# Two-group diffusion backbone on eight cores: the Fourier mixer's matmuls are pulled into the attention loop by a generator

## Chip, cores and metric

The kernel runs on the 8 cores of one Trainium2 chip, one launch, each core with its own share of the batch and no exchange between cores. The metric is device time in microseconds (us) of the slowest core. Before the change the median is 2359.58 us (2 runs, 2346.67 and 2372.48).

## The reference, cut to what matters

Two layers are applied to two groups of tokens: a context group (32 sequences of 256 tokens, 4 of them on each core) and a latent group (8 sequences of 1024 tokens, one on each core, which also attends to 512 cached keys and values). Layer 0 is the "even" mixer followed by a convolutional feed-forward, layer 1 a gated convolution followed by a feed-forward. The change is in the even mixer, which computes a Fourier mix and attention from one projection and joins them:

```python
def fourier_mix(f):
    fg = f.reshape(b, s, N_FOURIER_GROUPS, FOURIER_GROUP).astype(jnp.float32)
    out = jnp.fft.fft2(fg, axes=(1, 3), norm='ortho').real
    return out.reshape(b, s, FOURIER_WIDTH).astype(f.dtype)

def even_mixer(h, w_in, q_g, k_g, w_out, ctx_kv):
    proj = h @ w_in
    f, q, k, v = jnp.split(proj, [FOURIER_WIDTH, FOURIER_WIDTH + ATTN_WIDTH, ...], axis=-1)
    ...
    out = jnp.concatenate([fourier_mix(f), attn], axis=-1) @ w_out
```

The model width is 1024, the Fourier part 512 columns in 8 groups of 64, attention 8 heads of 64 with 2 key/value heads.

## The kernel before

Every operation is recorded by a helper (`MM`, `ACT`, `CP`, `TT`, ...) into a list for its engine, and each engine then runs its list in the order in which it was recorded. Before an operation stand the waits for the semaphores of those on other engines that it depends on. So the order of the Python code is the order on each engine, and PE's matmuls all have line 367, whatever calls them; DVE's casts and copies (`CP`) have line 386, ACT's line 373, DVE's `TT` line 376.

The program runs first the context group (h=0) and then the latent group (h=1), 1024 tokens each, through `mixer_even`, `ffn`, `mixer_conv` and `ffn`. In `mixer_even`:

- Lines 679 to 744 project eight tiles of 128 tokens to f (`fS`), q, k and v, normalise, and transpose q and k (`do_tr`).
- Lines 748 to 775 are the Fourier stage. The transform over the sequence is a matmul of `fS` with a cosine and a sine matrix (`dftp` of 256x256 for h=0, `dfts` of 1024x1024 for h=1, loaded into weight slots by POOL's DMA queue). A group of matmuls is summed in one PSUM bank and copied to `Gb` by ACT: for h=0 32 groups of two matmuls with 256 columns, for h=1 16 groups of eight with 512. The transform over the 64 columns of a group is then two matmuls with `BDc` and `BDsn` for each of eight 128x512 blocks, which DVE casts into `actA`. The banks turn over four (`mainrot`, 0 to 3).
- Lines 777 to 862 are attention. h=0 has 4 jobs (sequences) of 8 heads, h=1 has 2 jobs (halves of the queries) of 8 heads. A head goes over its key tiles in pairs: one pair in h=0, six in h=1. `qk2` makes the scores of a pair (two matmuls), `pv2` has ACT take exp of them (with two buffers `pT2`) and makes two P·V matmuls. `qk2` of the next pair is recorded ahead of `pv2` of this one. The normalisation of a head (`norm`: ACT's Ln of the sums, an f32 matmul with `onesf` that spreads them, ACT's exp, DVE's multiply into `actA`) is recorded in the next head, behind its first `pv2`. Scores use banks 0 to 3, P·V banks 4 and 5, the `onesf` matmul banks 6 and 7 (`brot`).
- In h=0 `bg_step` (a piece of the modulation matmuls, with a load of `w_ada`) follows every eighth head.
- `outproj_ln` then needs all of `actA`.

Weight loads go to six slots in turn (`wload`, line 399), a pinned slot is passed over, and POOL issues them in the order recorded, each as soon as its slot's last reader is done.

Of the kernel before, what the change touches and what calls it, by code (L numbers as in the profile page):

```python
# [10 lines left out]
AF = mybir.ActivationFunctionType  # L11
# [187 lines left out]
class Rot:  # L199
# [4 lines left out]
    def next(self):  # L204
        x = self.items[self.i % len(self.items)]
        self.i += 1
        return x
# [15 lines left out]
def build_program():  # L223
# [14 lines left out]
    dftp_in = din("dftp", [2, 256, 256])  # L238
    dfts_in = din("dfts", [2, 1024, 1024])
# [14 lines left out]
    actA = sb("actA", [128, 8, T], BF16)  # L254
    tA = [[Tile("A%d_%d" % (c, b)) for b in range(2)] for c in range(8)]
# [7 lines left out]
    tcbf = Tile("cbf")  # L263
    identb = cbf[:, 0:128]
    onesD = cbf[:, 128:256]
    BDc = cbf[:, 256:384]
    BDsn = cbf[:, 384:512]
# [47 lines left out]
    fS = carve(8 * 512).rearrange("p (i n) -> p i n", n=512)  # L315
    tfS = [Tile("fS%d" % i) for i in range(8)]
# [8 lines left out]
    Gb = carve(2 * 4 * T).rearrange("p (s c t) -> p s c t", s=2, c=4)  # L325
    tG = [[[Tile("G%d%d%d" % (s, c, b)) for b in range(2)] for c in range(4)] for s in range(2)]
# [39 lines left out]
    def MM(ps_ap, lhsT, rhs, start, stop, reads, writes):  # L366
        S.op("pe", lambda e: e.matmul(ps_ap, lhsT, rhs, start=start, stop=stop), reads, writes)  # L367
# [4 lines left out]
    def ACT(out, in_, func, reads, writes, scale=1.0, bias=0.0):  # L372
        S.op("act", lambda e: e.activation(out=out, in_=in_, func=func, scale=scale, bias=bias), reads, writes)  # L373
# [11 lines left out]
    def CP(out, in_, reads, writes, eng="dve"):  # L385
        S.op(eng, lambda e: e.tensor_copy(out=out, in_=in_), reads, writes)  # L386
# [12 lines left out]
    def wload(parts, pin=False):  # L399
        i = slot_rot.next()  # L400
        while i in pinned:
            i = slot_rot.next()
        if pin:
            pinned.add(i)
        for (view, nk, c0, ncols) in parts:
            tl = [tslot[i][0]] if c0 + ncols <= 256 else ([tslot[i][1]] if c0 >= 256 else tslot[i])
            src = view.rearrange("(k p) n -> p k n", p=128)
            dst = slots[i][:, 0:nk, c0:c0 + ncols]
            S.dma("pool", lambda e, dst=dst, src=src: e.dma_start(out=dst, in_=src), (), tl)  # L409
        return slots[i], tslot[i]  # L410

    def unpin(slot):
        for i_, sl_ in enumerate(slots):
            if sl_ is slot:
                pinned.discard(i_)
# [243 lines left out]
    def mixer_even(h):  # L659
# [85 lines left out]
        for w_ in (wf, wq, wkv):  # L745
            unpin(w_[0])

        if h == 0:
            nseq, Sq, nst = 4, 256, 2
            loads = [(cs, 0) for cs in range(2)]  # L750
        else:
            nseq, Sq, nst = 1, 1024, 8
            loads = [(cs, sbk) for cs in range(2) for sbk in range(2)]
        N1 = min(Sq, 512)
        for (cs, sbk) in loads:
            if h == 0:
                slot, tl = wload([(dftp_in[cs][:, :], 2, 0, 256)])
            else:
                slot, tl = wload([(dfts_in[cs][:, sbk * 512:(sbk + 1) * 512], 8, 0, 512)])
            for sq_ in range(nseq):  # L760
                for c in range(4):
                    pi = mainrot.next()
                    for st_ in range(nst):
                        ti_ = sq_ * nst + st_
                        MM(PS[pi][:, 0:N1], fS[:, ti_, c * 128:(c + 1) * 128], slot[:, st_, 0:N1], st_ == 0,
                           st_ == nst - 1, tl + [tfS[ti_]], [tps[pi]])
                    t0 = sq_ * Sq + sbk * 512
                    blk = t0 // 512
                    ACT(Gb[:, cs, c, t0:t0 + N1], PS[pi][:, 0:N1], AF.Copy, [tps[pi]], [tG[cs][c][blk]])
        for c in range(4):  # L770
            for blk in range(2):
                pi = mainrot.next()
                MM(PS[pi][:, :], BDc, Gb[:, 0, c, blk * 512:(blk + 1) * 512], True, False, [tcbf, tG[0][c][blk]], [tps[pi]])
                MM(PS[pi][:, :], BDsn, Gb[:, 1, c, blk * 512:(blk + 1) * 512], False, True, [tcbf, tG[1][c][blk]], [tps[pi]])
                CP(actA[:, c, blk * 512:(blk + 1) * 512], PS[pi][:, :], [tps[pi]], [tA[c][blk]])

        if h == 0:
            srot = Rot([(0,), (1,), (2,)])
        else:
            srot = Rot([(0, 1), (2, 3)])  # L780
        orot = Rot([4, 5])
        brot = Rot([6, 7])
        lrot = Rot([0, 1])
        p2rot = Rot([0, 1])
        pending_norm = []
# [4 lines left out]
        for (q0, Nq, ktiles) in jobs:  # L790
            qtl = [tqT[t] for t in range(q0 // 128, (q0 + Nq) // 128)]
            blk = q0 // 512
            for hd in range(8):
                kvh = hd // 4
                j = hd // 2
                base = (hd % 2) * 64
                po = orot.next()
                npair = len(ktiles) // 2
                sb_of = [None] * npair

                def qk2(pi_):
                    bks = srot.next()
                    sb_of[pi_] = bks
                    for u_ in range(2):
                        kt = ktiles[2 * pi_ + u_]
                        if h == 0:
                            dst = PS[bks[0]][:, u_ * 256:(u_ + 1) * 256]
                            tb = tps[bks[0]]
                        else:
                            dst = PS[bks[u_]][:, :]  # L810
                            tb = tps[bks[u_]]
                        MM(dst, kT[:, kvh, hd % 2, kt * 128:(kt + 1) * 128],
                           qT[:, j, q0:q0 + Nq], True, True, [tkT[kt], tkz] + qtl, [tb])

                def pv2(pi_):
                    bks = sb_of[pi_]
                    pb_ = p2rot.next()
                    if h == 0:
                        src = PS[bks[0]][:, :]
                    else:  # L820
                        src = PSall[:, bks[0] * 512:(bks[0] + 2) * 512]
                    ACT(pT2[pb_][:, 0:2 * Nq], src, AF.Exp, [tps[b_] for b_ in bks] + [tnegb], [tpT2[pb_]],
                        bias=negb[:, 0:1])
                    for u_ in range(2):
                        ci = 2 * pi_ + u_
                        kt = ktiles[ci]
                        rhs_ = pT2[pb_][:, u_ * Nq:(u_ + 1) * Nq]
                        if base == 0:
                            MM(PS[po][0:65, 0:Nq], vaug[:, kt, kvh, 0:65], rhs_, ci == 0, ci == 2 * npair - 1,
                               [tva[kt], tpT2[pb_]], [tps[po]])  # L830
                        else:
                            MM(PS[po][:, 0:Nq], vaug[:, kt, kvh, 64:192], rhs_, ci == 0, ci == 2 * npair - 1,
                               [tva[kt], tpT2[pb_]], [tps[po]])
                qk2(0)
                for pi_ in range(npair):
                    if pi_ + 1 < npair:
                        qk2(pi_ + 1)
                    pv2(pi_)
                    if pi_ == 0:
                        while pending_norm:  # L840
                            pending_norm.pop(0)()

                def norm(po=po, base=base, j=j, q0=q0, Nq=Nq, blk=blk):
                    rp = 64 if base == 0 else 0
                    li = lrot.next()
                    ACT(lnrow[li][rp:rp + 1, 0:Nq], PS[po][rp:rp + 1, 0:Nq], AF.Ln, [tps[po]], [tlnrow[li]])
                    bi = brot.next()
                    if base == 0:
                        MM(PS[bi][0:64, 0:Nq], onesf[64:65, 0:64], lnrow[li][64:65, 0:Nq], True, True,
                           [tonesf, tlnrow[li]], [tps[bi]])  # L850
                    else:
                        MM(PS[bi][:, 0:Nq], onesf[0:1, :], lnrow[li][0:1, 0:Nq], True, True,
                           [tonesf, tlnrow[li]], [tps[bi]])
                    ACT(recb[li][base:base + 64, 0:Nq], PS[bi][base:base + 64, 0:Nq], AF.Exp, [tps[bi]], [trecb[li]],
                        scale=-1.0)
                    TT(actA[base:base + 64, 4 + j, q0:q0 + Nq], PS[po][base:base + 64, 0:Nq],
                       recb[li][base:base + 64, 0:Nq], ALU.mult, [tps[po], trecb[li]], [tA[4 + j][blk]])
                pending_norm.append(norm)
                if h == 0 and hd == 7:
                    bg_step()  # L860
        while pending_norm:
            pending_norm.pop(0)()

        if h == 0:
            bg_until(12)
# [289 lines left out]
```

How the kernel before makes its waits and increments, by code:

```python
        def emit_engine(ename, eng):  # L151
            seen = {}
            for o in self.ops[ename]:
                waits = {}
                for d in o.deps:
                    if d.is_dma:
                        key = ("d", id(d.sem))
                        sem, val = d.sem, d.semval
                    else:
                        key = ("e", d.eng)
                        sem, val = esem[d.eng], d.mcount
                    if seen.get(key, 0) >= val:
                        continue
                    if key not in waits or waits[key][1] < val:
                        waits[key] = (sem, val)
                for key, (sem, val) in waits.items():
                    eng.wait_ge(sem, val)
                    seen[key] = val
                if o.fn is None:
                    continue
                ins = o.fn(eng)
                if o.is_dma:
                    ins.then_inc(o.sem, 16)
                elif o.milestone:
                    ins.then_inc(esem[ename], 1)
```

## Time and profile before

| | |
|---|---|
| median of the runs | 2359.58 us (2346.67 and 2372.48) |
| the profiled execution | 2360.66 us; the span of its slowest core 2359.1 us |
| PE busy | 1736.0 us, 74% of the span, 7840 matmuls |
| DVE busy | 1117.6 us, 47% |
| ACT busy | 980.5 us, 42% |
| POOL busy | 387.6 us, 16% |
| mean granted TensorE clock of that core | 0.850 |

The profile is of core 3, the slowest of eight (2300.7 to 2359.1 us). Busy shares are means over stages that differ, so the stages are read one by one below. The granted clock is 1.00 at 2.4 GHz and 0.50 at 1.2 GHz; values between are means over a stretch with both.

### The profile page before, as it was taken

What the parts mean: (1) busy time and instruction counts of PE and PEld (TensorE: products, weight loads), DVE (VectorE), ACT (ScalarE), POOL (GpSimd) and SP (SyncE); (2) the same over time, 40 slices, a digit from 0 to 9 for tenths busy, and PEclk for the clock granted to TensorE, in tenths of its full rate; (3) what the DMA queues carried; (4) which work ended last, traced back from release to release, by engine and by line L of the source; (5) the groups of instructions that cost most, each with busy time, mean ns of one, the idle gap of its engine ahead of it and who ended that gap; (6) DMA issues with size and microseconds to landing.
All of it is one profiled execution on the core that took longest, in us unless ns stands there. A gap on an engine that the chain in (4) does not pass through costs nothing.

```text
span 2359.1 us, 25989 instructions; the slowest of 8 cores (2300.7 to 2359.1 us)
## 1 busy us (share of the span) xinstructions
PE 1736.0 (74%) x7840; PEld 735.6 (31%) x7840; DVE 1117.6 (47%) x1884; ACT 980.5 (42%) x1499; POOL 387.6 (16%) x300
## 2 busy tenths in 40 slices
PE   0566768996889689877066777778849797798494
PEld 0232323442334234333033222233314343333142
DVE  1341256664344478703363100269961454699614
ACT  1243364331443555513322665564422534644223
POOL 1000102432031024400101000004430120044300
PEclk9885687787999799989578877789979899899797
DMA  9752725886098025360837000005434692054331
GB/s 193 99 78 38 96 29 71 105 111 95 4 89 108 0 27 74 44 98 1 196 55 104 4 0 0 0 1 72 62 43 66 58 103 36 1 72 62 48 62 72
DMA packets 218280, 146.04 MB, mean 62 GB/s; under 512 B 55328, under 2 KB 213920, under 8 KB 218144
## 3 DMA queue, kind: packets, MB, share of 16 engines
q0 software_dynamic: 210944, 125.58, 41.1%
q1 hardware_dynamic: 7200, 18.79, 2.4%
q8 instruction: 68, 1.11, 0.2%
q14 instruction: 68, 0.56, 0.1%
HBM read 260.48 MB, written 9.44 MB: 114 GB/s over the span
## 4 chain that ended last, share of the span: by engine, by line
PE 51%; DVE 17%; ACT 12%; issue 10%; DMA 9%; POOL 1%; DVEq 1%; ACTq 0%; POOLq 0%
PE psall L367 50%; DVE RR L379 7%; ACT RR L373 6%; DVE ntmp L376 4%; DMA slot<-w_down 3%; DVE RR L376 2%; DMA slot<-w_in_a 2%; ACT xTs L373 2%; ACT actA L373 2%; DMA slot<-w_ada 1%; DMA slot<-w_up 1%; ACT rstd_sb L373 1%; DVE RR L386 1%; DVEq L167 1%; DVE RR L692 1%
## 5 line engine op out<-in xcount | busy, mean ns | idle before, releaser
L367 PE MATMUL psall<-actA,slot 128*128 128x512 bf16 x3840 | 894.0, 395 | 82.7 <-DVE RR L379 31.8
L379 DVE SCALAR_TENSOR_TENSOR RR<-psall,vec,RR 128x510 f32<-128x510 f32 (+2 forms) x792 | 529.1, 686 | 112.3 <-ACT RR L373 71.7
L367 PEld LDWEIGHTS psall<-actA,slot 128*128 128x128 bf16 x3840 | 382.3, 101 | 580.3 <-issue 221.8
L367 PE MATMUL psall<-RR,slot 128*128 128x512 bf16 x1664 | 409.6, 403 | 121.3 <-DMA slot<-w_down 110.2
L376 POOL TENSOR_TENSOR RR<-RR 128x1024 bf16<-128x1024 f32 x88 | 205.9, 2349 | 930.0 <-ACT RR L373 341.1
L373 ACT ACTIVATE RR<-psall,vec 128x512 f32<-128x512 f32 x352 | 231.5, 686 | 269.0 <-PE psall L367 255.5
L379 DVE SCALAR_TENSOR_TENSOR xTs<-psall,dv,xTs 128x512 f32<-128x512 f32 x128 | 95.2, 750 | 452.1 <-PE psall L367 452.1
L367 PEld LDWEIGHTS psall<-RR,slot 128*128 128x128 bf16 x1664 | 170.1, 102 | 342.9 <-issue 171.8
L373 ACT ACTIVATE zb<-xTs 128x512 bf16<-128x512 f32 x128 | 80.3, 627 | 435.7 <-DVE xTs L379 419.6
L373 ACT ACTIVATE RR<-psall 128x512 f32<-128x512 f32 (+8 forms) x296 | 130.5, 465 | 255.1 <-PE psall L367 233.6
L367 PE MATMUL psall<-RR 128*128 128x512 bf16 (+3 forms) x512 | 165.2, 457 | 87.7 <-ACT RR L373 85.4
L373 ACT ACTIVATE RR<-RR 128x1024 f32<-128x1024 f32 (+1 forms) x136 | 107.3, 804 | 192.4 <-DVE RR L379 109.9
L367 PE MATMUL psall<-slot,actA 128*128 128x512 bf16 (+1 forms) x384 | 93.7, 411 | 88.2 <-DMA slot<-w_in_a 76.9
L376 DVE TENSOR_TENSOR actA<-psall,RR 64x256 bf16<-64x256 f32 (+1 forms) x48 | 24.5, 511 | 280.7 <-ACT RR L373 263.4
L373 ACT ACTIVATE RR<-psall,negb 128x1024 bf16<-128x1024 f32 (+1 forms) x128 | 126.6, 1005 | 65.0 <-PE psall L367 61.4
L367 PE MATMUL psall<-zb,cbfs 128*128 128x512 bf16 x128 | 51.4, 402 | 119.7 <-ACT zb L373 119.6
L373 ACT ACTIVATE xTs<-ntmp,dv 128x512 f32<-128x512 f32 x128 | 103.5, 809 | 64.5 <-DVE ntmp L376 64.5
L367 PEld LDWEIGHTS psall<-RR 128*128 128x128 bf16 (+1 forms) x512 | 48.7, 117 | 213.8 <-issue 203.8
L409 POOL DMA_DIRECT2D slot<-w_up x88 | 78.7, 898 | 140.8 <-PE psall L367 140.6
L376 DVE TENSOR_TENSOR ntmp<-ntmp,nmr_sb 128x512 f32<-128x512 f32 x128 | 88.6, 692 | 14.0 <-DVE ntmp L376 0.9
L376 DVE TENSOR_TENSOR ntmp<-xTs,rstd_sb 128x512 f32<-128x512 f32 x128 | 88.2, 689 | 11.4 <-ACT actA L373 11.1
L409 POOL DMA_DIRECT2D slot<-w_in_c x48 | 42.1, 890 | 273.4 <-PE psall L367 178.8
(68 smaller groups left out, 951.5 us busy)
## 6 DMA issues: line engine op xcount, KB each, us to landing
slot<-w_up POOLq DMA_DIRECT2D x88, 512.0 KB, 8.0
slot<-w_ada POOLq DMA_DIRECT2D x24, 1024.0 KB, 12.2
slot<-w_down POOLq DMA_DIRECT2D x16, 1024.0 KB, 19.8
slot<-w_in_c POOLq DMA_DIRECT2D x48, 256.0 KB, 5.8
xTs<-xT SPq DMA_DIRECT2D x16, 512.0 KB, 11.0
yT<-xTs SPq DMA_DIRECT2D x16, 512.0 KB, 3.7
slot<-w_down POOLq DMA_DIRECT2D x8, 768.0 KB, 26.1
slot<-w_in_a POOLq DMA_DIRECT2D x4, 1024.0 KB, 27.6
```

The costliest lines, as they stand in the source:

```text
L167: eng.wait_ge(sem, val)
L367: S.op("pe", lambda e: e.matmul(ps_ap, lhsT, rhs, start=start, stop=stop), reads, writes)
L373: S.op("act", lambda e: e.activation(out=out, in_=in_, func=func, scale=scale, bias=bias), reads, writes)
L376: S.op(eng, lambda e: e.tensor_tensor(out=out, in0=in0, in1=in1, op=op), reads, writes)
L379: S.op("dve", lambda e: e.scalar_tensor_tensor(out=out, in0=in0, scalar=scalar, in1=in1, op0=op0, op1=op1), reads, writes)
L386: S.op(eng, lambda e: e.tensor_copy(out=out, in_=in_), reads, writes)
L409: S.dma("pool", lambda e, dst=dst, src=src: e.dma_start(out=dst, in_=src), (), tl)
L692: S.op("dve", lambda e: e.tensor_reduce(out=msb[:, 0:10], in_=sqbuf[:, :].rearrange("p (h d) -> p h d", d=64), op=ALU.add, axis=AX.X), [ts ...
```

## The change

The Fourier stage becomes a generator that yields after each of its matmuls. `fourier_pull(n)` takes n of them; it is called after each pair of key tiles, behind the `norm` of the head before where that is due, with n = 3 for h=0 (one pair a head, 32 calls, 80 matmuls) and n = 2 for h=1 (six pairs a head, 96 calls, 144 matmuls). All groups use one bank (7), and `brot` keeps only bank 6. The sequence transform's sums are copied to `Gb` by DVE (`CP`) instead of ACT. The matrices' slots are pinned while in use, and a load is recorded when its first matmul is pulled. What is left after the loop is pulled there.

```diff
--- before.py
+++ after.py
@@ -745,41 +745,55 @@
         for w_ in (wf, wq, wkv):
             unpin(w_[0])
 
-        if h == 0:
-            nseq, Sq, nst = 4, 256, 2
-            loads = [(cs, 0) for cs in range(2)]
-        else:
-            nseq, Sq, nst = 1, 1024, 8
-            loads = [(cs, sbk) for cs in range(2) for sbk in range(2)]
-        N1 = min(Sq, 512)
-        for (cs, sbk) in loads:
+        def fourier_steps():
             if h == 0:
-                slot, tl = wload([(dftp_in[cs][:, :], 2, 0, 256)])
+                nseq, Sq, nst = 4, 256, 2
+                loads = [(cs, 0) for cs in range(2)]
             else:
-                slot, tl = wload([(dfts_in[cs][:, sbk * 512:(sbk + 1) * 512], 8, 0, 512)])
-            for sq_ in range(nseq):
-                for c in range(4):
-                    pi = mainrot.next()
-                    for st_ in range(nst):
-                        ti_ = sq_ * nst + st_
-                        MM(PS[pi][:, 0:N1], fS[:, ti_, c * 128:(c + 1) * 128], slot[:, st_, 0:N1], st_ == 0,
-                           st_ == nst - 1, tl + [tfS[ti_]], [tps[pi]])
-                    t0 = sq_ * Sq + sbk * 512
-                    blk = t0 // 512
-                    ACT(Gb[:, cs, c, t0:t0 + N1], PS[pi][:, 0:N1], AF.Copy, [tps[pi]], [tG[cs][c][blk]])
-        for c in range(4):
-            for blk in range(2):
-                pi = mainrot.next()
-                MM(PS[pi][:, :], BDc, Gb[:, 0, c, blk * 512:(blk + 1) * 512], True, False, [tcbf, tG[0][c][blk]], [tps[pi]])
-                MM(PS[pi][:, :], BDsn, Gb[:, 1, c, blk * 512:(blk + 1) * 512], False, True, [tcbf, tG[1][c][blk]], [tps[pi]])
-                CP(actA[:, c, blk * 512:(blk + 1) * 512], PS[pi][:, :], [tps[pi]], [tA[c][blk]])
+                nseq, Sq, nst = 1, 1024, 8
+                loads = [(cs, sbk) for cs in range(2) for sbk in range(2)]
+            N1 = min(Sq, 512)
+            FB = 7
+            for (cs, sbk) in loads:
+                if h == 0:
+                    slot, tl = wload([(dftp_in[cs][:, :], 2, 0, 256)], pin=True)
+                else:
+                    slot, tl = wload([(dfts_in[cs][:, sbk * 512:(sbk + 1) * 512], 8, 0, 512)], pin=True)
+                for sq_ in range(nseq):
+                    for c in range(4):
+                        for st_ in range(nst):
+                            ti_ = sq_ * nst + st_
+                            MM(PS[FB][:, 0:N1], fS[:, ti_, c * 128:(c + 1) * 128], slot[:, st_, 0:N1], st_ == 0,
+                               st_ == nst - 1, tl + [tfS[ti_]], [tps[FB]])
+                            yield
+                        t0 = sq_ * Sq + sbk * 512
+                        blk_ = t0 // 512
+                        CP(Gb[:, cs, c, t0:t0 + N1], PS[FB][:, 0:N1], [tps[FB]], [tG[cs][c][blk_]])
+                unpin(slot)
+            for c in range(4):
+                for blk_ in range(2):
+                    MM(PS[FB][:, :], BDc, Gb[:, 0, c, blk_ * 512:(blk_ + 1) * 512], True, False,
+                       [tcbf, tG[0][c][blk_]], [tps[FB]])
+                    yield
+                    MM(PS[FB][:, :], BDsn, Gb[:, 1, c, blk_ * 512:(blk_ + 1) * 512], False, True,
+                       [tcbf, tG[1][c][blk_]], [tps[FB]])
+                    yield
+                    CP(actA[:, c, blk_ * 512:(blk_ + 1) * 512], PS[FB][:, :], [tps[FB]], [tA[c][blk_]])
+        fgen = fourier_steps()
+
+        def fourier_pull(n):
+            for _ in range(n):
+                try:
+                    next(fgen)
+                except StopIteration:
+                    return
 
         if h == 0:
             srot = Rot([(0,), (1,), (2,)])
         else:
             srot = Rot([(0, 1), (2, 3)])
         orot = Rot([4, 5])
-        brot = Rot([6, 7])
+        brot = Rot([6])
         lrot = Rot([0, 1])
         p2rot = Rot([0, 1])
         pending_norm = []
@@ -839,6 +853,7 @@
                     if pi_ == 0:
                         while pending_norm:
                             pending_norm.pop(0)()
+                    fourier_pull(2 if h == 1 else 3)
 
                 def norm(po=po, base=base, j=j, q0=q0, Nq=Nq, blk=blk):
                     rp = 64 if base == 0 else 0
@@ -860,6 +875,7 @@
                     bg_step()
         while pending_norm:
             pending_norm.pop(0)()
+        fourier_pull(100000)
 
         if h == 0:
             bg_until(12)
```

On PE, in the context group (h=0), one head before: its score pair, its two P·V matmuls, and the `onesf` matmul of the head ahead of it (`RR` holds nearly all operands here).

```order
L367 MATMUL psall<-RR 128x256 x2
L367 MATMUL psall<-RR 128x256 [waits sem_act,sem_dve]
L367 MATMUL psall<-RR 128x256
L367 MATMUL psall<-RR,onesf 64x256 [waits sem_act]
L367 MATMUL psall<-RR 128x256 x2
L367 MATMUL psall<-RR 65x256 [waits sem_act,sem_dve]
```

The same place now, two heads; `slot4` holds the cosine matrix.

```order
L367 MATMUL psall<-RR 128x256 [waits sem_act]
L367 MATMUL psall<-RR 128x256
L367 MATMUL psall<-RR,onesf 64x256 [waits sem_act]
L367 MATMUL psall<-slot4,RR 128x256
L367 MATMUL psall<-slot4,RR 128x256 [waits sem_dve]
L367 MATMUL psall<-slot4,RR 128x256
L367 MATMUL psall<-RR 128x256 x2
L367 MATMUL psall<-RR 65x256 [waits sem_act]
L367 MATMUL psall<-RR 65x256
L367 MATMUL psall<-RR,onesf 128x256 [waits sem_act]
L367 MATMUL psall<-slot4,RR 128x256 [waits sem_dve]
L367 MATMUL psall<-slot4,RR 128x256
```

Three Fourier matmuls stand between `onesf` and the next head's score pair, and one or two of them wait for DVE (a third row with this wait follows the last one shown).

On DVE, at the same heads, the difference (- before, + now; the old stage's eight casts were a block ahead of the loop):

```order
-L386 CAST actA<-psall 128x512 x8
-L376 TENSOR_TENSOR actA<-psall,RR 64x256 x7
-L376 TENSOR_TENSOR mod_sb<-psall,vec 128x8
+L386 CAST RR<-psall 128x256
+L376 TENSOR_TENSOR actA<-psall,RR 64x256
+L386 CAST RR<-psall 128x256
+L376 TENSOR_TENSOR actA<-psall,RR 64x256
+L386 CAST RR<-psall 128x256 x2
+L376 TENSOR_TENSOR actA<-psall,RR 64x256
+L386 CAST RR<-psall 128x256
```

One or two casts of bank 7 now stand behind each head's multiply into `actA`.

On PE, in the latent group (h=1), at the end of the second head and the start of the third: the last pair, the score pairs of the next head, its first P·V, `onesf`. Before, and then now:

```order
L367 MATMUL psall<-RR 128x512 [waits sem_act]
L367 MATMUL psall<-RR 128x512 x5
L367 MATMUL psall<-RR 65x512 [waits sem_act,sem_dve]
L367 MATMUL psall<-RR 65x512
L367 MATMUL psall<-RR,onesf 128x512 [waits sem_act]
L367 MATMUL psall<-RR 128x512 x2
```

```order
L367 MATMUL psall<-slot3,RR 128x512 x2
L367 MATMUL psall<-RR 128x512 x4
L367 MATMUL psall<-RR 65x512 [waits sem_act]
L367 MATMUL psall<-RR 65x512
L367 MATMUL psall<-RR,onesf 128x512 [waits sem_act]
L367 MATMUL psall<-slot3,RR 128x512 [waits sem_dve]
L367 MATMUL psall<-slot3,RR 128x512
L367 MATMUL psall<-RR 128x512 x2
```

Two Fourier matmuls stand behind each pair, and here, where a bank was filled at the end of the head before, the first of them waits for DVE.

## Rows read from the trace of the kernel before

**Rows 1.** The page's chain that ended last, share of the span by line.

```profile
PE psall L367 50%; DVE RR L379 7%; ACT RR L373 6%; DVE ntmp L376 4%; DMA slot<-w_down 3%; DVE RR L376 2%; DMA slot<-w_in_a 2%; ACT xTs L373 2%; ACT actA L373 2%; DMA slot<-w_ada 1%; DMA slot<-w_up 1%; ACT rstd_sb L373 1%; DVE RR L386 1%; DVEq L167 1%; DVE RR L692 1%
```

**Rows 2.** Timeline, PE, h=0's Fourier stage: start us, us, what, [idle before <-releaser].

```profile
150.52 10.36 PE L367 MATMUL psall<-slot,RR 128*128 128x256 bf16 x64
160.78 3.92 PE L367 MATMUL psall<-RR,cbfs 128*128 128x512 bf16 x16
164.71 0.38 PE L367 MATMUL psall<-RR 128*128 128x256 bf16 x2
```

**Rows 3.** Busy time by stretches, h=0: stage, loop (columns named in the first line).

```profile
core 3: us, PE busy (x) PEld busy (x) DVE busy (x) ACT busy (x) POOL busy (x), PEclk, DMA share, GB/s
150.50:164.70 14.20, 14.19 (x83) 7.24 (x81) 4.13 (x9) 9.66 (x32) 0.00 (x0) 0.85 1.06 155
172.00:270.00 98.00, 65.68 (x267) 21.84 (x266) 12.59 (x32) 39.77 (x87) 5.26 (x6) 0.50 0.40 54
```

**Rows 4.** Timeline, all engines, one head of h=0's loop.

```profile
171.96 0.61 PE L367 MATMUL psall<-RR 128*128 128x256 bf16 x2
172.13 0.38 ACT L373 ACTIVATE RR<-psall 64x256 f32<-64x256 f32 x1 [1.85 <-PE psall L367]
172.68 0.43 DVE L376 TENSOR_TENSOR actA<-psall,RR 64x256 bf16<-64x256 f32 x1 [3.04 <-PE psall L367]
172.72 0.69 ACT L373 ACTIVATE RR<-psall,negb 128x512 bf16<-128x512 f32 x1 [0.22 <-PE psall L367]
...
173.75 0.58 PE L367 MATMUL psall<-RR 128*128 128x256 bf16 x2 [1.18 <-ACT RR L373]
...
174.26 1.11 PE L367 MATMUL psall<-RR,onesf 1*64 1x256 f32 x2
...
175.31 0.61 PE L367 MATMUL psall<-RR 128*128 128x256 bf16 x2
```

**Rows 5.** Timeline, DVE: a 128x8 row of h=0, casts and multiply of h=1.

```profile
149.70 0.16 DVE L376 TENSOR_TENSOR mod_sb<-psall,vec 128x8 f32<-128x8 f32 x1
...
1297.25 4.88 DVE L386 CAST actA<-psall 128x512 bf16<-128x512 f32 x8 [28.88 <-PE psall L367]
1314.03 0.68 DVE L376 TENSOR_TENSOR actA<-psall,RR 64x512 bf16<-64x512 f32 x1 [11.90 <-ACT RR L373]
```

**Rows 6.** Timeline, PE, h=1's Fourier stage and the first scores behind it.

```profile
1267.05 29.66 PE L367 MATMUL psall<-slot,RR 128*128 128x512 bf16 x128
1296.55 3.93 PE L367 MATMUL psall<-RR,cbfs 128*128 128x512 bf16 x16
1300.48 0.38 PE L367 MATMUL psall<-RR 128*128 128x512 bf16 x1
...
1302.27 0.38 PE L367 MATMUL psall<-RR 128*128 128x512 bf16 x1 [0.22 <-DVE actA L386]
```

**Rows 7.** Busy time by stretches, h=1: stage, 13 heads, one head.

```profile
1267.00:1300.50 33.50, 33.49 (x148) 14.38 (x145) 4.16 (x9) 9.55 (x16) 5.25 (x6) 0.94 0.76 96
1311.60:1472.10 160.50, 117.20 (x338) 35.43 (x339) 8.95 (x13) 98.95 (x105) 0.00 (x0) 0.80 0.00 0
1348.00:1359.20 11.20, 7.29 (x27) 2.27 (x28) 0.69 (x1) 7.62 (x9) 0.00 (x0) 1.00 0.00 1
```

**Rows 8.** Timeline, PE, that head: first P·V, next scores, second P·V, next head.

```profile
1348.09 0.59 PE L367 MATMUL psall<-RR 128*65 128x512 bf16 x2 [1.08 <-ACT RR L373]
...
1349.67 0.60 PE L367 MATMUL psall<-RR 128*128 128x512 bf16 x2
1351.76 2.03 PE L367 MATMUL psall<-RR 128*65 128x512 bf16 x8 [1.49 <-ACT RR L373]
...
1359.17 0.59 PE L367 MATMUL psall<-RR 128*128 128x512 bf16 x2 [1.08 <-ACT RR L373]
```

**Rows 9.** Timeline, ACT, h=1: six exps of a head, the normalisation's exp, one exp.

```profile
1301.55 7.18 ACT L373 ACTIVATE RR<-psall,negb 128x1024 bf16<-128x1024 f32 x6 [4.15 <-PE psall L367]
1310.33 1.11 ACT L373 ACTIVATE RR<-psall,negb 128x1024 bf16<-128x1024 f32 x1 [1.60 <-PE psall L367]
...
1313.34 0.59 ACT L373 ACTIVATE RR<-psall 64x512 f32<-64x512 f32 x1 [1.28 <-PE psall L367]
```

**Rows 10.** The page's DMA issues: KB each, median us to landing.

```profile
slot<-w_ada POOLq DMA_DIRECT2D x24, 1024.0 KB, 12.2
```

## The prediction

> **What bounds the kernel now.** I read the chain of waits first: half of the span is the matmul line [rows 1], so PE work, and whatever PE stands waiting for, is what counts. Then I read the stretches that the change touches, one after the other on the engines. In each of the two groups the Fourier stage is a block of its own ahead of attention in which PE never waits: 150.52 to 164.71 us, 14.2 us, in the context group h=0 [rows 2], and 1267.05 to 1300.48 us, 33.4 us, in the latent group h=1 [rows 6]. Together 47.6 us, 2.0% of the span: that is the most the change can take away. What it must be paid with is read from the attention loops.
>
> In h=0 one head takes 3.35 us, from one score pair (128x256 x2 at 171.96) to the next (175.31) [rows 4], and no engine is full. It is a ring of waits: score pair 0.61, 0.15 to the exp, exp 0.69, 0.34 until P·V begins (the 1.18 that PE waits), 0.51 until the `onesf` matmuls, 1.05 until the next score pair. Beside it runs the tail of the head before: exp of 64x256 (172.13), then DVE's multiply into actA (172.68 + 0.43 = 173.11), which is over 1.15 us after the score pair was issued. The granted clock there is 0.50, that is 1.2 GHz [rows 3].
>
> In h=1 a head has six pairs of key tiles, and the score pair of the next one is issued ahead of P·V. 13 heads in 160.5 us (the row has 13 DVE multiplies, one for each) make 12.35 us a head at a mean granted clock of 0.80 [rows 7], 60% of the time at 2.4 GHz and 40% at 1.2. A head wholly at 1.00 took 11.08 us, from 1348.09 to 1359.17 [rows 7, 8]. At full clock ACT sets the pace, six exps in 7.18 us [rows 9].
>
> **Group h=0, term by term.** 80 matmuls move, three after each head, into the place between `onesf` and the next score pair, so into the ring and not into PE's wait, which lies ahead of P·V. The price of a matmul: 128 of 512 columns took 29.66 us at a mean clock of 0.94 [rows 6, 7], so 0.218 at 1.00, 0.435 at 0.50, and half of that, 0.22, for 256 columns.
>
> The larger price is the single bank. A group is two matmuls, DVE casts the bank, and the next group starts only then, where the old stage had four banks. DVE works in the order written, and in a pass the actA multiply stands ahead of the cast. So a cast that belongs to the start of a pass runs at 1.15 us after `onesf` at the earliest, though its sum was ready a whole head before. A cast of 512 columns takes 4.88/8 = 0.61 us [rows 5]; 256 columns of it the trace doesn't show. Bounds are 0.16 (the 128x8 row) and 0.61. I take 0.35, as the actA multiply falls by 0.25 from 512 to 256 columns [rows 4, 5]. From the last cast's end (1297.25 + 4.88 = 1302.13) to the matmul that waits for it (1302.27) are 0.14 [rows 5, 6]; from the end of the matmuls to the cast 0.10 (the first pair, issued at 1296.55, ends at 1296.55 + 0.22 + 0.38, the cast starts at 1297.25).
>
> Three steps a pass and two in a group give two kinds of pass in turn. Even: one matmul, cast, two matmuls: 1.15 + 0.35 + 0.14 = 1.64, and 2 x 0.22: 2.08 us later for the score pair. Odd: cast, two matmuls, cast, one matmul: 1.64 + 0.61 + 0.10 + 0.35 + 0.14 + 0.22 = 3.06. The 64 matmuls of the first part are 21.3 passes: 10.67 x 5.14 = 54.8. The last 16 have 512 columns and casts of 0.61: even 1.15 + 0.61 + 0.14 + 0.87 = 2.77; odd 1.90 + 1.04 + 0.10 + 0.61 + 0.14 + 0.43 = 4.22; 5.33 passes, 18.6. The first pass has no tail to wait for, minus 1.6. Sum 71.8 us of delay for 14.2 removed: **+57.6 us**. With casts at their bounds, 32 of them shift it by -6 or +8. ACT's 32 copies go away, but ACT was not on this path.
>
> Here a rule stands against the change. The 1.18 us that PE waits ahead of P·V are of no use to matmuls that stand behind it: in the trace the next head's score pair, whose operands were ready since the projection, was not begun in that wait either [rows 4]. The Trainium skill (TensorE: Matmul & The Clock Gate, section Step-by-step: what each phase is for) says that only weight loads are pulled ahead and matmuls stay in program order. By that the moved matmuls lengthen the ring; if PE could slip them in, the first rival's sum would hold.
>
> The second dftp load now stands behind a w_ada load on POOL's queue, issued after head 7, and is needed three heads, some 18 us, later. A w_ada load lands in 12.2 us [rows 10]; I cost it at nothing and keep 5 us for the upper end.
>
> **Group h=1, term by term.** 144 matmuls move, two after each pair of tiles, so 12 of the 16 heads carry them. **-33.4 us** for the stage. At full clock the ring of two pairs in flight was P·V 0.435, score pair 0.435, 0.17 + 0.09 to the exp, exp 1.11 [rows 9], 0.15 back, 2.39 for two pairs, 1.20 each, which is what ACT shows (7.18/6). With two Fourier matmuls it is 2.82, 1.41 each: +0.21 on four of the pairs. After the first pair they lie in the 1.49 us that PE waits there [rows 8] and cost nothing. After the last pair the next head's score pair is late by all of 0.43. Together +1.27: 12.35 us a head at full clock, exactly the present mean. At half clock PE is the limit, and five of six pairs cost 0.87 each, +4.35. A half-clock head is now about 14.9 (0.6/11.08 + 0.4/14.9 = 1/12.35), then 19.2.
>
> So the clock decides. The clock falls around a head's end, where PE waits 1.1 us ahead of the first P·V and 1.49 ahead of the second [rows 8], and the new matmuls fill up to 0.9 of the latter. The Trainium skill (same page, section What's actually happening) says that the gate is throttled by default and activity releases it; the trace agrees as far as the stage without waits ran at 0.94 and the loop at 0.80. By the rule alone the loop would stay at 1.00, the second rival. I take 0.90, between 0.80 and 1.00: 1/(0.8/12.35 + 0.2/19.2) = 13.3, +0.95 x 12 = **+11.5**. Ends: 0 at 1.00, and +25 at 0.80 (14.4 a head).
>
> Every four passes a bank is full. In every second head (six in all) its cast stands behind the actA multiply of 0.68 on DVE, and PE waits: exp 0.59, multiply 0.68, cast 0.61, 0.34 between, 2.2 us after `onesf`, then Fourier and score pairs 0.87: 3.1 instead of the 2.09 from 1349.67 to 1351.76 [rows 5, 8, 9]. At least 1.0 each: **+7** (6 to 11). Elsewhere the cast (0.61 + 0.24) lies beside the next score pair and P·V. One bank less for `onesf` costs nothing: its bank was read a head before.
>
> **Sum.** 57.6 - 33.4 + 11.5 + 7 = +42.7 us on the profiled execution's 2360.66, **2403 us**. That execution lies between the two runs (2346.67 and 2372.48), 1.1 above their median of 2359.58; against the median it is +1.9%. What a measurement can tell from no change is about 2%, so this stands at the edge, 2407.
>
> **Rivals.**
> 1. *Not slower: the h=0 matmuls are hidden.* If PE or DVE ran ahead, the 0.66 us of three matmuls would fit the 1.18 us wait, and h=0 would give its 14.2 back whole: -14.2 - 14.9 = -29, 2331 us. For it: the wait is there in each head. Against: the score pair that doesn't use it. It decides from where a pass costs under 14.2 + 14.9 = 29.1 over 27 passes, 1.08 us, where I have 2.7.
> 2. *The clock in h=1 stays at 1.00*, as PE is denser: 2403 - 11.5 = 2392.
> 3. *The clock in h=1 doesn't rise, or falls*: at 0.80, 2403 + 13.5 = 2417. At 0.50 throughout a head goes from 12.35 to 19.2: +82 in place of 11.5, 2474. For it: the first P·V of a head waits as before, and the new stalls behind DVE are in just that place.
>
> **How the numbers follow.** My sum 0.52; rival 1 0.06; rival 2 0.17; rival 3 at 0.80 0.20 and at 0.50 0.05. My sum's own range is 2390 to 2418 (casts, clock, the late load). 2376 to 2432 leaves out rival 1, the worst of rival 3 and what is missed on both sides, about 0.2. Slower by over 2% are rival 3 and some 0.22 of my own case that falls above 2407: 0.47. Faster by over 2% has no mechanism here: 0.02. Within 2%: 0.51.
>
> **What would show it.** Right: h=0 passes alternate between about 5.4 and 6.4 us, with PE waiting for DVE's cast twice in odd ones and once in even ones, and the h=0 loop is some 72 us longer in all; the h=1 heads that carry Fourier take 12.3 to 13.5 us, the last four as before. Wrong: h=0 heads near 4 us (rival 1), a granted clock in the first 12 heads of h=1 at 1.00 (rival 2) or at 0.80 and below (rival 3). A stretch outside both attention loops that changes length would be something I have not seen.

## The result, and the profile after the change

The changed kernel takes 2389.08 us in the median of all its runs, against 2349.45 us before. The ratio, from which runs of a few per cent more, in which one half of the chip had a lower clock, are left out, is **1.0184, with a 95% interval of 1.0156 to 1.0213**: slower by 1.8%, about 43 us. The forecast was 2403 us and +1.9%.

The profile after is of core 6, that before of core 3, and the two spans (2383.1 and 2359.1) are only 24 us apart. That is not the change: the stretch between the two attention loops differs by 21 to 44 us from core to core in every profile here, and core 3 had 991 us there before, the longest of its profile. So stretches are compared, as means over the eight cores. "Context stretch" is from the last transposes of the projection to the first output-projection matmul in h=0, Fourier stage and attention together; "latent stretch" the same in h=1.

| kernel | context stretch, us | between, us | latent stretch, us | ratio to before |
|---|---|---|---|---|
| before | 125.8 | 967 | 231.8 | 1 |
| after | 185.6 | 963 | 222.9 | 1.0184 (1.0156 to 1.0213) |

The context stretch lies between 185.4 and 185.8 us on all eight cores (125.6 to 126.1 before), the latent one between 218.8 and 224.1 (230.9 to 232.5). So 59.8 us are lost in one group and 8.9 won in the other, +50.9; the other stretches take about 8 back, which is less than they scatter.

The page after, busy times, and the chain that ended last by line:

```profile
PE 1718.0 (72%) x7840; PEld 731.6 (31%) x7840; DVE 1136.2 (48%) x1932; ACT 962.9 (40%) x1451; POOL 387.6 (16%) x300
...
PE psall L367 48%; DVE RR L379 7%; ACT RR L373 6%; DVE ntmp L376 4%; DMA slot<-w_down 3%; DMA slot<-w_in_a 2%; DVE RR L376 2%; ACT xTs L373 2%; ACT actA L373 2%; DMA slot<-w_up 1%; DVE RR L386 1%; DMA slot<-w_ada 1%; ACT rstd_sb L373 1%; DVEq L167 1%; DVE xTs L379 1%
```

PE does the same 7840 matmuls, 48 copies went from ACT (1499 before, 1451) to DVE (1884, 1932). The chain by line hardly tells that anything happened [rows 1]: all of it is in two stretches of under a tenth of the span each.

Two heads of the context loop after, timeline of all engines (start us, us, what, [idle before <-releaser]), from one `onesf` to the next score pairs:

```profile
157.50 0.64 PE L367 MATMUL psall<-RR 128*128 128x256 bf16 x2
...
159.12 0.61 PE L367 MATMUL psall<-RR 128*65 128x256 bf16 x2 [0.98 <-ACT RR L373]
...
159.66 1.21 PE L367 MATMUL psall<-RR,onesf 1*128 1x256 f32 x2
160.97 0.38 ACT L373 ACTIVATE RR<-psall 64x256 f32<-64x256 f32 x1 [1.74 <-PE psall L367]
161.52 0.43 DVE L376 TENSOR_TENSOR actA<-psall,RR 64x256 bf16<-64x256 f32 x1 [4.54 <-ACT RR L373]
161.98 0.42 DVE L386 CAST RR<-psall 128x256 bf16<-128x256 f32 x1
...
162.55 0.58 PE L367 MATMUL psall<-slot,RR 128*128 128x256 bf16 x2 [1.68 <-DVE RR L386]
163.24 0.42 DVE L386 CAST RR<-psall 128x256 bf16<-128x256 f32 x1 [0.83 <-PE psall L367]
...
163.81 0.37 PE L367 MATMUL psall<-slot,RR 128*128 128x256 bf16 x1 [0.68 <-DVE RR L386]
...
163.97 0.63 PE L367 MATMUL psall<-RR 128*128 128x256 bf16 x2
...
167.14 0.39 PE L367 MATMUL psall<-slot,RR 128*128 128x256 bf16 x1
...
168.79 0.58 PE L367 MATMUL psall<-slot,RR 128*128 128x256 bf16 x2 [1.25 <-DVE RR L386]
...
169.17 0.63 PE L367 MATMUL psall<-RR 128*128 128x256 bf16 x2
```

It answers to [rows 4], where one score pair followed the other after 3.35 us. Now it is 157.50 to 163.97, 6.47 us, and 163.97 to 169.17, 5.20. In the first of the two, an odd pass, PE waits 1.68 us with a bank that was full long before: the multiply into actA (161.52) comes first on DVE, and the cast that frees the bank stands behind it (161.98). Then PE waits another 0.68 for the cast of the group it has just made. In the second, an even pass, it waits once, 1.25.

What PE waited for in the context loop (engine, line waited for: us in total, times, longest), and behind it the same for the latent one:

```profile
PE psall L367 <- DVE RR L386: 39.5, 32, 2.1
PE psall L367 <- ACT RR L373: 32.4, 32, 1.4
PE psall L367 <- DVE actA L386: 10.7, 7, 2.1
...
PE psall L367 <- ACT RR L373: 19.9, 29, 1.0
PE psall L367 <- DVE RR L386: 12.3, 5, 2.5
PE psall L370 <- DVE RR L386: 10.2, 1, 10.2
PE psall L367 <- DVE actA L386: 2.3, 1, 2.3
```

In the context loop the wait for ACT, one for each head, is still there, and 50.2 us of waiting for DVE's casts have come on top. In the latent loop six waits for casts hold 14.6 us (the 10.2 belong to the transposes ahead of it).

Busy time by stretches after: the context loop; all 12 latent heads with Fourier matmuls; then five single heads, of which the first stands ahead of any late cast (columns as in [rows 3]; the clock is the number behind POOL's):

```profile
175.00:315.00 140.00, 74.05 (x298) 25.82 (x298) 25.32 (x59) 31.45 (x68) 7.77 (x9) 0.50 0.40 54
...
1309.20:1480.50 171.30, 135.05 (x454) 45.74 (x454) 23.39 (x34) 91.23 (x95) 5.25 (x6) 0.86 0.14 19
1321.10:1335.80 14.70, 12.29 (x38) 4.11 (x39) 1.38 (x2) 7.72 (x9) 0.00 (x0) 0.77 0.00 0
1379.30:1393.90 14.60, 12.40 (x38) 3.98 (x38) 1.38 (x2) 7.66 (x9) 1.75 (x2) 0.77 0.56 72
1409.00:1421.20 12.20, 9.77 (x39) 3.25 (x40) 1.37 (x2) 7.72 (x9) 1.30 (x2) 1.00 0.00 0
1421.20:1436.20 15.00, 11.18 (x38) 3.92 (x39) 2.08 (x3) 7.68 (x9) 0.45 (x1) 0.89 0.54 70
1436.20:1448.40 12.20, 9.79 (x39) 3.26 (x40) 1.38 (x2) 7.72 (x9) 0.00 (x0) 1.00 0.01 1
```

The context loop stays at 0.50, as in [rows 3]. A latent head with Fourier matmuls at a clock of 1.00 takes 12.2 us (12.35 was forecast); the mean of the 12 is 171.3/12 = 14.3. Each second head has a third DVE operation (x3), the late cast, and takes 15 us. This is how such a head begins, the timeline of PE and of DVE: first P·V, `onesf`, and then nothing for 2.42 us, while DVE makes the multiply and, behind it, the cast:

```profile
1335.82 0.59 PE L367 MATMUL psall<-RR 128*65 128x512 bf16 x2 [0.98 <-ACT RR L373]
1336.34 1.12 PE L367 MATMUL psall<-RR,onesf 1*128 1x512 f32 x2
1338.32 0.69 DVE L376 TENSOR_TENSOR actA<-psall,RR 64x512 bf16<-64x512 f32 x1 [11.00 <-ACT RR L373]
1339.05 0.69 DVE L386 CAST RR<-psall 128x512 bf16<-128x512 f32 x1
1339.89 0.59 PE L367 MATMUL psall<-slot,RR 128*128 128x512 bf16 x2 [2.42 <-DVE RR L386]
1340.32 1.55 PE L367 MATMUL psall<-RR 128*128 128x512 bf16 x4
```

### The profile page after: what moved, and what is told of

It reads as the page before. It is cut to its first block, busy times and chain, and to the rows that moved or that the text cites. A ratio compares the mean times of both kernels' runs of the same rounds, so it can differ in the third digit from the quotient of the medians.

```text
span 2383.1 us, 25912 instructions; the slowest of 8 cores (2355.1 to 2383.1 us)
## 1 busy us (share of the span) xinstructions
PE 1718.0 (72%) x7840; PEld 731.6 (31%) x7840; DVE 1136.2 (48%) x1932; ACT 962.9 (40%) x1451; POOL 387.6 (16%) x300
## 4 chain that ended last, share of the span: by engine, by line
PE 49%; DVE 18%; ACT 11%; issue 10%; DMA 9%; POOL 1%; DVEq 1%; ACTq 0%; POOLq 0%
PE psall L367 48%; DVE RR L379 7%; ACT RR L373 6%; DVE ntmp L376 4%; DMA slot<-w_down 3%; DMA slot<-w_in_a 2%; DVE RR L376 2%; ACT xTs L373 2%; ACT actA L373 2%; DMA slot<-w_up 1%; DVE RR L386 1%; DMA slot<-w_ada 1%; ACT rstd_sb L373 1%; DVEq L167 1%; DVE xTs L379 1%
## 5 line engine op out<-in xcount | busy, mean ns | idle before, releaser
L367 PE MATMUL psall<-actA,slot 128*128 128x512 bf16 x3840 | 869.3, 387 | 86.7 <-DVE RR L379 30.7
L367 PEld LDWEIGHTS psall<-actA,slot 128*128 128x128 bf16 x3840 | 376.6, 99 | 565.7 <-issue 149.4
L373 ACT ACTIVATE RR<-psall 128x512 f32<-128x512 f32 (+5 forms) x248 | 111.3, 464 | 224.9 <-PE psall L367 203.7
L367 PE MATMUL psall<-slot,RR 128*128 128x512 bf16 (+1 forms) x192 | 64.9, 418 | 50.9 <-DVE RR L386 50.6
```

## The experiments

The theory to test: the loss is in the context group, because the matmuls stand in a ring of waits at a place that PE can't use as slack, and most of it is the wait for a single bank whose cast stands behind another operation on DVE; the gain in the latent group is real and is cut by the same cast. The rivals: the bank's turnaround alone, whatever the order on DVE; PE using its wait for later matmuls; effects outside the two loops. Edits are shown against the changed kernel where nothing else is said.

| kernel | context stretch, us | latent stretch, us | ratio to before (95%) |
|---|---|---|---|
| e1, only the latent group changed | 125.8 | 221.2 | 0.9929 (0.9910 to 0.9947) |
| e2, only the context group changed | 185.6 | 229.8 | 1.0218 (1.0190 to 1.0246) |
| e3 and e8, cast recorded early | 166.9 | 205.4 | 1.0090 (1.0056 to 1.0125), by e8 |
| e4, and two banks in h=0 | 134.9 | 206.2 | 0.9931 (0.9904 to 0.9957) |
| e5, and pulled ahead of P·V | 118.0 | 190.1 | 0.9781 (0.9762 to 0.9800) |
| e6, only pulled ahead of P·V | 143.6 | 190.6 | 0.9906 (0.9887 to 0.9925) |
| e7, e5 with both loads first | 113.2 | 188.9 | 0.9807 (0.9747 to 0.9866) |

**e1, one group alone.** The context group gets the old stage and both `onesf` banks back.

```diff
-        fgen = fourier_steps()
+        fgen = fourier_steps() if h != 0 else iter(())
+        if h == 0:
+            # the stage as before: four banks, copies to Gb on ACT
...
-        brot = Rot([6])
+        brot = Rot([6, 7]) if h == 0 else Rot([6])
```

> The context group keeps its Fourier stage ahead of attention as before (four banks, ACT's copies); only the latent group is interleaved. My theory: the two groups are independent, so the context stretch is back at 125.7 us and the latent one stays at the 223 us of the changed kernel (232 before): 9 us faster than before, ratio 0.996. Rival: the stretches outside the loops moved too (they were about 6 us shorter in the mean of the cores after the change), by the shift of weight slots that the context group brings; then this run lacks that and is nearer to 0.999 or above.

Faster by 0.7% (0.5 to 0.9), 17 us, where 9 were expected. The context stretch is that of before to a tenth, the latent one won 10.6 us. The rest, some 6 us, lies in the stretches that the kernel doesn't change, whose mean between the loops is 963 us in this profile and 967 in that of before. The rival, that what the other stretches gain needs the context group's edit, doesn't hold.

**e2, the other group alone.** The same with `h == 1`.

> Only the context group is interleaved; the latent group keeps its Fourier stage ahead of attention. My theory: the context stretch is 185.5 us as in the changed kernel (125.7 before), the latent one 232: 60 us slower than before, ratio 1.025. Rival: part of the 60 us is given back later, as weights arrive earlier relative to PE; then below 1.020.

Slower by 2.2%, 51 us, against 60 expected. The context stretch is 185.6 us as forecast; the latent one is 2 us shorter than before and the stretch between 6. So some of the loss seems to come back, though not below the 1.020 that was named for it, and e1 shows about as much without any such loss; by these runs a real give-back and scatter from profile to profile can't be told apart. The two groups' shares are plain: -0.7% and +2.2% make +1.5%, and 1.84% (1.56 to 2.13) was measured.

**e3, the order on DVE alone.** The cast is recorded with the group's last matmul, so it stands on DVE ahead of the next head's multiply instead of behind it. Nothing else moves.

```diff
-                            yield
+                            if st_ < nst - 1:
+                                yield
...
                         CP(Gb[:, cs, c, t0:t0 + N1], PS[FB][:, 0:N1], [tps[FB]], [tG[cs][c][blk_]])
+                        yield
```

(and likewise for the second transform)

> The cast of a full bank is recorded right behind the group's last matmul instead of at the next pull, so on DVE it stands ahead of the next head's multiply into actA; still one bank. My theory (the cast waits behind that multiply): odd passes of the context loop lose their first wait, a head falls from 6.47 to about 5.3 us, the context stretch from 185.5 to about 169; in the latent group the wait of 2.4 us in every second head goes, those heads fall from 15.4 to 13.2 us, the stretch from 223 to 210. Ratio to before about 1.006. Rival: the single bank as such (cast, then matmul) is the cost, and the order on DVE is not; then 1.018 as the changed kernel.

Both expectations held: 166.9 us in the context stretch (169), 205.4 in the latent one (210). An odd pass in e3, timeline of all engines:

```profile
172.24 0.63 PE L367 MATMUL psall<-RR 128*128 128x256 bf16 x2
172.62 0.42 DVE L386 CAST RR<-psall 128x256 bf16<-128x256 f32 x1 [0.91 <-PE psall L367]
...
175.54 0.61 PE L367 MATMUL psall<-slot,RR 128*128 128x256 bf16 x2
...
176.37 0.43 DVE L376 TENSOR_TENSOR actA<-psall,RR 64x256 bf16<-64x256 f32 x1 [3.33 <-ACT RR L373]
176.82 0.42 DVE L386 CAST RR<-psall 128x256 bf16<-128x256 f32 x1
...
177.40 0.37 PE L367 MATMUL psall<-slot,RR 128*128 128x256 bf16 x1 [1.25 <-DVE RR L386]
...
177.56 0.64 PE L367 MATMUL psall<-RR 128*128 128x256 bf16 x2
```

The bank is now emptied at 172.62, beside the score pair, and the two matmuls at 175.54 follow `onesf` without a wait. Score pair to score pair is 172.24 to 177.56, 5.32 us instead of 6.47. What stays is the second cast, again behind the multiply. In the latent group the 12 heads lost their long waits: `onesf` to `onesf` is 12.9 us (1305.76 to 1447.91 over 11 heads), the 12 heads take 154.2 us instead of 171.3, and the clock is higher:

```profile
1293.20:1447.40 154.20, 125.88 (x455) 42.30 (x456) 24.07 (x35) 90.59 (x95) 5.25 (x6) 0.92 0.16 21
```

Its first run gave no interval for the whole time; e8 is the same kernel once more.

> The early cast alone once more, since most executions of its first run were disturbed. My theory as there, by the stretches it showed (context 167, latent 205.5 us): 15 us of the sum over before (126 and 232), ratio 1.004 to 1.007. Rival, the bank alone being the cost: 1.018.

1.0090 (1.0056 to 1.0125), and the same two stretches. The rival (1.018) is out: the order on DVE is worth 18.7 us of the context loss, and in the latent group 17.5, twice what that group had gained.

**e4, the bank.** e3 with a second bank for the Fourier sums of the context group.

```diff
-            FB = 7
+            frot = Rot([7, 3]) if h == 0 else Rot([7])
...
                     for c in range(4):
+                        FB = frot.next()
```

> As the early cast, and in the context group the Fourier sums turn over two banks (7 and 3, which scores don't use there). My theory: PE no longer waits for DVE there; what is left is the three matmuls themselves, which stand in the ring between onesf and the next score pair: a head of 3.35 + 0.66 = 4.0 us, the context stretch 133 us, still 7 longer than before though the stage is gone; latent stretch as with the early cast, 210. Ratio to before about 0.994. Rival: PE can take the matmuls in its wait ahead of P.V; then heads stay at 3.35 and the context stretch is 112 us, ratio 0.985.

134.9 us (133 expected), ratio 0.9931. The rows of PE's timeline show the point that decides against the rival that PE uses its wait for later matmuls:

```profile
172.47 0.63 PE L367 MATMUL psall<-RR 128*128 128x256 bf16 x2
174.20 0.58 PE L367 MATMUL psall<-RR 128*128 128x256 bf16 x2 [1.09 <-ACT RR L373]
174.71 1.11 PE L367 MATMUL psall<-RR,onesf 1*64 1x256 f32 x2
175.75 0.82 PE L367 MATMUL psall<-slot,RR 128*128 128x256 bf16 x3
176.37 0.63 PE L367 MATMUL psall<-RR 128*128 128x256 bf16 x2
```

No wait for DVE is left, the three Fourier matmuls run in one go, and a head takes 172.47 to 176.37, 3.90 us. Ahead of P·V PE waits 1.09 us as before the change, with three matmuls whose operands have long been there standing two places further back. They lengthen the head by 0.55 us (3.90 against 3.35) and leave the wait as it was. The Trainium skill's rule (TensorE: Matmul & The Clock Gate, Step-by-step: what each phase is for), that matmuls stay in program order, agrees with these rows.

**e5, the place.** e4 with the pull moved from behind a pair's P·V to ahead of it, behind the recording of the exp.

```diff
                     ACT(pT2[pb_][:, 0:2 * Nq], src, AF.Exp, ..., bias=negb[:, 0:1])
+                    fourier_pull(2 if h == 1 else 3)
                     for u_ in range(2):
...
-                    fourier_pull(2 if h == 1 else 3)
```

> As the run with two banks and the early cast, but the Fourier matmuls are pulled ahead of a pair's two P.V matmuls (behind the scores, beside the exp) instead of behind them. My theory (PE runs its list in order, so only matmuls that stand ahead of the waiting one can use the wait): in the context group the three matmuls (0.66 us) lie in the 1.09 us that P.V waits, a head is 3.35 us again and the context stretch 112 us (125.7 before, 134 with two banks); in the latent group a pair at full clock falls from 1.41 to 1.30 us and the next head's scores are no longer late, the stretch falls from 205.5 to about 196. Ratio to before 0.979. Rival: P.V is delayed by what stands ahead of it (in the last passes three matmuls of 512 columns take 1.3 us, over the wait), or the latent loop is held by something else than PE's order; then the context stretch stays near 134 or the latent one near 205, ratio 0.985 to 0.993.

0.9781 (0.9762 to 0.9800; 0.979 expected): **2.2% faster than before** and, by the two ratios, 4% faster than the changed kernel. PE's timeline in e5:

```profile
170.60 0.61 PE L367 MATMUL psall<-RR 128*128 128x256 bf16 x2
...
171.00 0.85 PE L367 MATMUL psall<-slot,RR 128*128 128x256 bf16 x3
...
172.30 0.61 PE L367 MATMUL psall<-RR 128*65 128x256 bf16 x2 [0.45 <-ACT RR L373]
...
173.99 0.61 PE L367 MATMUL psall<-RR 128*128 128x256 bf16 x2
```

The same three matmuls stand in the wait for the exp, of which 0.45 is left, and a head is 3.39 us. The latent stretch fell from 206 to 190 us, more than the 196 expected. The context stretch is 118.0 and not 112. One cause shows in the waits of this run:

```profile
PE psall L367 <- DMA slot<-dftp: 6.6, 1, 6.6
```

This is the wait for the second matrix on the slowest core. All eight cores have it, 2.3 to 7.0 us, 5.0 on the mean.

**e6, the place alone.** The changed kernel with only the pull moved: one bank, late cast.

> The changed kernel with the place of the pull alone altered: ahead of P.V, one bank, the cast recorded at the next pull. My theory: in the context group the multiply into actA of the head before ends 1.15 us after the score pair was issued, casts come behind it, P.V came at 1.79; so odd passes cost 1.4 us, even ones 0.4, the last ones 2.6 and 1.1: 28.6 us for 14.2 saved, context stretch 140 us against 185.5. In the latent group no cast of the first part falls behind a multiply any more, so no head waits 2.4 us: 196 us against 223. Ratio to before 0.991. Rival: the bank's turnaround is the cost wherever the matmuls stand; then the context stretch stays above 165.

0.9906 (0.991), 143.6 us in the context stretch (140), 190.6 in the latent one (196). One line's place is worth 42 us in the context group, without a second bank and without the early cast, and 32 in the latent group: there no cast of the sequence transform holds PE up any more. One cast of the second transform still stands behind the multiply, as this row of PE shows:

```profile
1402.33 0.88 PE L367 MATMUL psall<-RR,cbfs 128*128 128x512 bf16 x2 [1.74 <-DVE actA L386]
```

That the scores of the next pair no longer stand behind Fourier matmuls is part of the edit; what it is worth apart from the cast was not measured.

**e7, the load.** e5 with both dftp loads recorded at the first pull, ahead of the w_ada load.

```diff
+            pre = [wload([(dftp_in[cs][:, :], 2, 0, 256)], pin=True) for cs in range(2)] if h == 0 else None
...
-                    slot, tl = wload([(dftp_in[cs][:, :], 2, 0, 256)], pin=True)
+                    slot, tl = pre[cs]
```

> As the run with the pull ahead of P.V, and both matrices of the context group are loaded at the first pull, so that the second one stands ahead of the w_ada load on POOL's queue, as before the change. My theory: in that run PE waited 6.6 us for this load, as its faster heads need it earlier; the context stretch falls from 118 us to about 112 (125.7 before, less the stage of 14.2), the latent one stays at 190. Ratio to before 0.9755. Rival: the load is late because POOL's queue is busy with w_ada anyway, whatever the order; then nothing changes, 0.978.

The wait for the load is gone and the context stretch is 113.2 us on the mean, 4.8 less. In the whole time it doesn't show: 0.9807 (0.9747 to 0.9866), an interval that holds both e5's ratio and the expected 0.9755. That the stretch got shorter is shown; that the kernel got faster by it is not.

## Why the prediction was right, step by step

**The context group: right, +59.8 us against +57.6.** The stage of 14.2 us went and the passes brought 74.0, where 71.8 was worked out. The passes came out as worked: 6.47 and 5.20 us a head against 6.41 and 5.43. The step named as the larger price, the single bank with its cast behind the multiply, is shown by e3 (18.7 us for the order) and e4 (32 more for the bank). The terms were off a little in both ways: the cast of 256 columns took 0.42 us where 0.35 was taken, inside its bounds. e4 leaves +9.1 over before, e5 and e7 take that and more away. So the loss of 59.8 us divides, in the order in which the experiments undid it, into 18.7 for the cast's place on DVE, 32.0 for the single bank, and 9.1 for the matmuls in the ring less the stage that went. Undone in another order the shares differ: the place of the pull alone is worth 42 (e6). The change also moved the copies to `Gb` from ACT to DVE; no run leaves them on ACT, so what that alone costs is not known.

**The latent group: right in sign, too good by 6 us.** -8.9 us came, -14.9 was the sum. The step that failed is the last one, "at least 1.0 each: +7 (6 to 11)" for the cast that stands behind the multiply in every second head. e3 takes out this order alone and wins 17.5 us, so the six waits cost 2.9 each. The wait itself was read rightly (2.2 us behind `onesf` forecast, 2.4 measured), but not what follows it. Take the head at 1421.20, 15.0 us against 12.2 for the one before it, both from core 6. Its second P·V begins at about 1426.2 (estimated: two matmuls of 0.22 behind 1425.73, when the score pair was issued), some 5.0 us after the first, where the head before needed 3.5 (1409.04 to 1412.58): 1.5 us late, not 1.0. From there to its end it takes another 10.0 us instead of 8.6, and this rest begins with 3.4 us at a granted clock of 0.53 (first row the head before, then this head):

```profile
1412.60:1421.20 8.60, 7.15 (x31) 2.58 (x32) 0.69 (x1) 5.46 (x6) 1.30 (x2) 1.00 0.00 0
1426.20:1429.60 3.40, 3.40 (x10) 1.29 (x9) 0.00 (x0) 1.49 (x2) 0.00 (x0) 0.53 0.63 85
1429.60:1436.20 6.60, 5.26 (x23) 1.81 (x22) 0.69 (x1) 4.18 (x5) 0.00 (x0) 1.00 0.00 0
```

So in this head about half of the 2.9 is lateness that the next pairs don't make up, and half comes with the lower clock, as the third rival had it ("the new stalls behind DVE are in just that place"); one head doesn't give the mean of the six, which take 14.9 to 16.3 us. Nor does the wait alone decide the clock. The heads without it take 13.2 us on the mean. Right behind a head with the wait there are some of 12.2 at a clock of 1.00 and one of 14.6 at 0.77, and the second head, which has no such wait ahead of it, ran at 0.77 too. With the waits gone the 12 heads ran at a mean clock of 0.92 instead of 0.86. The term for the clock came out better than I had it: without the waits a head is 12.9 us, +0.57 over 12.35 and not +0.95.

**The stage that goes, 33.4 us, and the head at full clock: right.** Heads at a clock of 1.00 take 12.2 us (12.35).

**The load of the second matrix: right to cost it at nothing here**, as PE didn't wait for it on any core after the change. Faster heads do: 0.4 to 3.0 us on four cores in e4 (1.0 of the +9.1 above, on the mean), 2.4 to 4.6 on six in e6, 2.3 to 7.0 on all in e5, and with the load moved ahead, in e7, none.

**The sum: right to 1 us, and that by luck.** The two stretches gave +50.9 where the sum had +42.7, so the terms were 8 us too low, 6 of them in the latent group. The measured ratio is +43 us; the difference of about 8 us, for which the sum had no term, lies in the stretches outside the loops. The 2403 us itself is 14 above the measured median, mostly because the sum starts from the profiled execution of 2360.66 us, 11 above the median of 2349.45. The stretch between the loops is some 951 or 975 us from core to core in most profiles here, whichever group is changed, and anywhere from 947 to 991 in that of before, so 8 us of a mean can be scatter. It was named as a thing I would not have seen, and it stays open.

**The rivals.** The first (the matmuls hidden, 2331) is refuted by the rows of e4: PE leaves its wait empty. The second (a clock of 1.00 throughout) didn't come, 0.86. The third was half right: the clock rose from 0.80 only to 0.86, between its 0.80 and the 0.90 that I took.

## What to carry to other kernels

Work that is interleaved to fill a wait must stand ahead of the instruction that waits, on each in-order engine that it uses: here one line's place was worth 74 us in the two stretches and made 0.9% faster out of 1.8% slower. A sum that is drained from one bank needs its copy recorded as soon as the bank is full, since any operation recorded in between is in front of it. And a loop that is a ring of waits with no full engine (3.35 us a head, PE idle for a third of it) lengthens by everything that is put into the ring, however idle the engines look.

## What the runs showed of the hardware

- DVE's cast of 128x512 from PSUM takes 0.61 us a piece in a row of eight [rows 5] and 0.69 as a single one in the loop; a single one of 128x256 takes 0.42.
- The granted clock of the latent loop differs between kernels in which PE never waits longer than 2.5 us: 0.80 before [rows 7], 0.86 after, 0.92 with the early cast, with single heads at 1.00 and at 0.77 in one loop. What makes it fall in one head and not in the next was not found.
- In most profiles here the stretch between the loops has one of two lengths, by core, some 24 us apart, whichever group is changed (in e1 as in e2). What decides it stays open.
